# A hybrid decoder block on one core: low-weight products interleaved one by one with high-weight products

### What is the reference?

```python
h = rms_norm(x, g_mix[layer])
proj = h @ w_in[layer] + b_in[layer]
q, k, v, cb, cc, cx, ga, gc = jnp.split(proj, pts, axis=-1)
...
y_attn = sliding_window_attention(q, k, v, sinks[layer]) @ w_attn_o[layer]
y_conv = (cb * causal_short_conv(cc * cx, w_conv[layer])) @ w_conv_o[layer]
merged = jax.nn.sigmoid(ga) * y_attn + jax.nn.sigmoid(gc) * y_conv
x = x + merged @ w_out[layer]
h = rms_norm(x, g_ffn[layer])
x = x + moe_ffn(h, w_router[layer], b_router[layer], w_gate[layer], b_gate[layer],
                w_up[layer], b_up[layer], w_down[layer], b_down[layer])
return rms_norm(x, g_final)
```

### What does the change do?

In `project_both` the eight low-weight products of a half no longer follow its eight high-weight products; each follows the high-weight product of the same k. The wait for wL moves with them: it now stands behind the first high-weight product. The products, their operands and the bank are the same; the order of additions into the bank changes. `project_T`, `project` and `project_first` are not touched.

```diff
                     for k in range(KB):
                         pe.matmul(bank(b[m]).rearrange("p (x t) -> p x t", x=2), wH[:, par, m, k, :], both[:, :, k, :],
                                   start=(k == 0), stop=(k == KB - 1))
-                    pe.wait_ge((wL0_ready, wL1_ready)[m], n + 1)
-                    for k in range(KB):
+                        if k == 0:
+                            pe.wait_ge((wL0_ready, wL1_ready)[m], n + 1)
                         mm = pe.matmul(bank(b[m], 0, T), wL[:, par, m, k, :], both[:, 0, k, :], start=False, stop=(k == KB - 1),
                                        skip_group_check=True)
                     mm.then_inc(blocks_done, 1)
```

### Where does the old version spend its time?

The page is one execution under the profiler, slowest core; times in us unless marked ns, Lnnn a source line. Parts: engine busy times, 40 slices in busy tenths (PEclk is TensorE's granted clock), DMA queues, the critical chain, the costliest instruction groups (busy, mean ns, idle before and its releaser), DMA issues.

```text
span 1161.1 us, 14240 instructions
## 1 busy us (share of the span) xinstructions
PE 1120.4 (97%) x5623; PEld 522.9 (45%) x5623; DVE 359.9 (31%) x684; ACT 238.9 (21%) x426; POOL 26.9 (2%) x59
## 2 busy tenths in 40 slices
PE   8999999999999999999999999999999999999997
PEld 7888888973333333333333333333333333333332
DVE  6988897742111112112111111111111111111111
ACT  6676765421000000100010000000000000000002
POOL 2100000000000000000000000000000000000000
PEclk9999999999999999999999999999999999999999
DMA  9455749899999999999999999999999999999996
GB/s 295 157 175 169 263 143 350 298 407 428 428 427 434 427 430 432 427 432 430 430 432 430 435 433 432 432 426 433 429 432 433 427 437 433 432 430 424 430 423 244
DMA packets 62913, 447.44 MB, mean 385 GB/s; under 512 B 4649, under 2 KB 44933, under 8 KB 46501
## 3 DMA queue, kind: packets, MB, share of 16 engines
q1 hardware_dynamic: 62608, 446.93, 92.9%
q10 hardware_dynamic: 277, 0.12, 0.0%
HBM read 445.59 MB, written 1.05 MB: 385 GB/s over the span
## 4 chain that ended last, share of the span: by engine, by line
PE 75%; DMA 23%; ACT 0%; DVE 0%; issue 0%; POOL 0%; ACTq 0%; DVEq 0%; POOLq 0%
PE psum L831 42%; DMA ring<-in_w_up 20%; PE psum L540 10%; PE psum L544 5%; PE psum L845 4%; PE psum L761 4%; DMA ring<-in_w_down 3%; PE psum L560 2%; PE psum L769 1%; PE psum L858 1%; PE psum L797 1%; PE psum L610 0%; PE psum L852 0%; PE psum L600 0%; PE psum L526 0%; PE psum L874 0%
## 5 line engine op out<-in xcount | busy, mean ns | idle before, releaser
L831 PE MATMUL psum<-ring,work 128*64 128x512 f32 x3072 | 693.1, 601 | 27.0 <-DMA ring<-in_w_up 21.6
L831 PEld LDWEIGHTS psum<-ring,work 128*64 128x64 f32 x3072 | 217.6, 138 | 453.6 <-issue 406.0
L1522 DVE TENSOR_SCALAR work<-psum 128x512 f32<-128x512 f32 x32 | 22.1, 692 | 285.2 <-PE psum L831 285.2
L540 PE MATMUL psum<-hh,w 128*128 128x512 f32 x384 | 97.4, 395 | 0.0
L1266 DVE TENSOR_TENSOR w<-ring,w 128x1024 fp32r<-128x1024 f32 x74 | 90.4, 1264 | 8.6 <-ACT w L1015 8.3
L1527 DVE TENSOR_SCALAR work<-psum 128x512 f32<-128x512 f32 x32 | 22.1, 692 | 196.4 <-PE psum L831 196.4
L1175 ACT COPY work<-psum 128x512 f32<-128x512 f32 x32 | 18.8, 587 | 301.9 <-PE psum L858 301.8
L1015 ACT CAST w<-ring 128x1024 fp32r<-128x1024 f32 x74 | 74.2, 1049 | 28.3 <-PE psum L544 15.2
L1545 DVE TENSOR_TENSOR work<-psum,g2k 128x256 f32<-128x256 f32 x62 | 23.4, 419 | 168.7 <-PE psum L769 168.7
L540 PEld LDWEIGHTS psum<-hh,w 128*128 128x128 f32 x384 | 68.9, 189 | 15.0 <-ACT w L1015 1.3
L1184 ACT ACTIVATE work<-work 128x512 f32<-128x512 f32 x32 | 20.1, 630 | 230.4 <-DVE work L1522 230.4
(11 more groups left out here) (210 smaller groups left out, 688.5 us busy)
## 6 DMA issues: line engine op xcount, KB each, us to landing
ring<-in_w_gate SPq DMA_DIRECT2D x25, 4096.0 KB, 39.5
ring<-in_w_down SPq DMA_DIRECT2D x25, 4096.0 KB, 39.7
ring<-in_w_up SPq DMA_DIRECT2D x20, 4096.0 KB, 37.1
ring<-in_w_up SPq DMA_DIRECT2D x23, 2048.0 KB, 35.5
ring<-in_w_gate SPq DMA_DIRECT2D x13, 2048.0 KB, 13.1
ring<-in_w_in SPq DMA_DIRECT2D x25, 1024.0 KB, 5.1
ring<-in_w_down SPq DMA_DIRECT2D x8, 2048.0 KB, 13.3
ring<-in_w_down SPq DMA_DIRECT2D x10, 1024.0 KB, 37.4
```

Source lines behind the costliest of these rows:

```text
L540: pe.matmul(bank(b[m]).rearrange("p (x t) -> p x t", x=2), wH[:, par, m, k, :], both[:, :, k, :], start=(k == 0), stop=(k == KB - 1))
L831: mm = pe.matmul(to, src[:, k, :], moving, start=(bias_of is None and k == 0), stop=(k == KB - 1), tile_position=(0, 64 * h))
```

### How fast was the old version?

| what | value |
|---|---|
| time, median of 3 runs | 1161.87 us (1161.51 to 1163.4) |
| time of the profiled execution | 1162.93 us |
| its span | 1161.1 us |
| TensorE busy | 1120.4 us, 97% |
| VectorE busy | 359.9 us, 31% |
| ScalarE busy | 238.9 us, 21% |
| high-weight products (L540) | 10% of the chain that ended last |
| low-weight products (L544) | 5% of the chain that ended last |

### What happened to the run time?

Change in run time: +0.56%.

The kernel after takes 1168.94 us (median of 4 runs, 1168.44 to 1169.3) against 1161.88 us before (median of 4): 7.06 us more. Over all runs the ratio is 1.0056 with a 95% interval of 1.0044 to 1.0068, that is 5.1 to 7.9 us (the two medians alone give 1.0061). The forecast was 1168.5 us.

The account below looks back on a forecast made before the run. TensorE was taken to bound the loop and branches; four groups of heads at 1.35 us (5.4) plus 1.5 for the branches gave 6.9 us, taken as 6.6 after absorption: 1168.5 us, range 1163.5 to 1172.5.

Parts of the forecast that it names:

- Steps of TensorE: Loop and branches: a high-low pair of products costs 0.35 us whether runs alternate by eight or one; nothing counted.
- The counter-case: Alternation hides a weight load per long product, 0.01 us on 992 steps; kernel 1159 us; faster by over 0.2%: chance 0.08.
- x_conv, 0.8 us each: x_conv's first half, four groups of heads: TensorE wants wL at 71.94, ready 72.5; with weight load, about 0.8 us stall.
- Convolution gate, 0.55 us each: Convolution gate's first half, four groups of heads: about 0.7 us stall, cut to 0.55 because the first delay takes some.
- Branches, 1.5 us: Branches after the loop: two stalls of the same size as the loop's, 1.5 us as an estimate.
- Little absorbed later: End of branches: DMAs 0.68 busy, queue waits for buffers, so experts' weights start later too; 6.9 us becomes 6.6.

### Why was the prediction right?

**The main cause.** In each half of a projection TensorE multiplies the high part of the weights, then the low part wL, which VectorE computes. The change makes TensorE wait for wL 1.6 us earlier in each half, and in ten of 62 halves (x_conv and convolution gate in each of four groups of heads, two pieces of the attention branch aa) VectorE is not done by then. In the trace those ten stalls make 6.5 of the 7.03 us that are lost by the end of the branches. Moving only the wait, with the products left in the order of before, took 1169.15 us, 6.95 us more than the 1162.2 us of the kernel before on the same chip. Interleaving only where wL was ready took 1163.45 us there, 1.25 us more.

**Steps of TensorE: nearly right.** The prediction counted nothing for them, since the old order already shows both transitions (0.23 us from a high to a low start, 0.119 us from a low one on). In after, away from the stalls and from the first step behind other products, the two are 0.23 to 0.24 and 0.11 to 0.12 us. The counter-case, in which a weight load hidden under each long product saves 10 us, did not come about. What the prediction missed is small: interleaved halves added up to 0.05 us each, 0.56 us in the trace of after and 1.25 us in the medians of the kernel interleaved where wL was ready.

**x_conv, 0.8 us each: right.** Measured 1.17, 0.85, 0.70 and 0.82 us, mean 0.89. The reading was TensorE's start of the half plus one product, against VectorE's start plus half of its pair of subtractions (0.56 us late), and then 0.24 us for the weight load. In the group that was read VectorE was 0.67 us late in after; the restart cost 0.15 us (0.05 from the end of wL to the next start in each of the ten halves, and 0.10 more in the step behind it). The two misses cancel. The subtraction follows the rotation of q, which waits for q's own products; so this lateness comes back with every group, however late TensorE already is. Exchanging the rotation and this subtraction removed these four stalls and nothing else of the ten.

**Convolution gate, 0.55 us each: the size right, its reason mostly not.** The rows gave 0.7 us; the prediction took some of it off because the stall in x_conv delays TensorE and VectorE is not held as long. Measured 0.39, 0.45, 0.63 and 0.66 us, mean 0.53. But VectorE is held nearly as long, because it waits for what TensorE makes behind that stall. With the wait moved alone, wL ended 0.72 us behind the half's first product in groups two to four, exactly as in the trace of before, where x_conv does not stall; only in the first group did this fall, from 1.00 to 0.73 us. Those stalls were 0.56 to 0.57 us all the same, because 0.7 was too large to begin with: in the trace of before the step behind that first product takes 0.31 us and not 0.23, and the restart costs 0.15 us and not 0.24. That the mean came out close to 0.55 is partly luck. With x_conv's wL made earlier, so that x_conv did not stall, these stalls were 0.77 to 0.87 us, but there VectorE also waits 0.25 us for ScalarE on the way, so this does not show that a stall in x_conv shortens the next one.

**Branches, 1.5 us: too large.** Two pieces of aa stall, as counted, but for 0.41 and 0.39 us, 0.80 us together. The prediction took a stall's size from the loop. Reading these two from the trace of before would not have done better: there wL ends 0.27 and 0.85 us behind the new place of the wait, which with the restart makes 1.4 us. The 0.85 us shrank to 0.21 us in after. It had shrunk to 0.34 us in the kernel interleaved where wL was ready too, in which nothing stalls, so the first of the two stalls need not be the reason; it stays open.

**Little absorbed later: right as far as the runs can tell.** 6.5 us of stalls and 0.56 us of creep make 7.03 us up to the end of the branches, and the medians differ by 7.06 us; with an interval of 5.1 to 7.9 us, so close an agreement is chance. The experts' loads wait for buffers that these stages free; their DMA gap moved 6 us later with a share of 0.64 against 0.68, and TensorE was still 6.84 to 7.18 us behind at 625 us. From 650 us on TensorE itself waits for the weights, and it is 4.0 to 7.4 us behind in after: the transfers have moved back too. The 0.3 us that the prediction took off here are too few to be seen. That and the missing creep outweigh the excess in the branches, and the sum of 6.6 us came out 0.5 us short.

The Trainium skill, page "TensorE: Matmul & The Clock Gate", section "Step-by-step: what each phase is for", says that matmuls stay in program order and only weight loads are pulled ahead. The trace agrees as far as it goes: in the 0.95 us from the first high-weight product of x_conv to its low one no later high-weight product starts, though its operands are there. TensorE's granted clock stays at 1.00 (2.4 GHz) in the windows of the loop and the branches in both traces, so no part of the loss is the clock's.

### What carries over to other kernels?

When a reordering moves a consumer's wait, compare the producer's end with the new place of the wait, half by half. Done for all 62 halves in the trace of before, this names exactly the ten that stalled: in them wL ends 0.27 to 1.12 us too late for the new place, in the other 52 it is early, by as little as 0.12 us. The seven high-weight products between the old place and the new one had been hiding this lateness, and the trace of before shows no wait for it at all. TensorE had no idle time in these stages, so all ten stalls, 6.5 us, were still there when it left them. A stall need not shorten the next one: ask whether the late producer is held by the same delay. If an interleaved order is wanted, first move the producer's work ahead, and expect the next late producer to take back part of it; here 3.5 us were won and about 1.5 us lost again.

### What did the runs show of the hardware?

Alternating 512- and 256-column products did not keep one pace. A half of the old order took 2.79 us. Interleaved halves took about 2.77 us in some stretches and 2.82 in others, and a stretch kept its pace over several halves. In the second group of heads of after (slower) and the third (faster), matmul starts from the timelines:

```profile
88.00 0.28 PE L544 MATMUL psum<-hh,w 128*128 128x256 f32 x1
88.12 0.40 PE L540 MATMUL psum<-hh,w 128*128 128x512 f32 x1
88.36 0.28 PE L544 MATMUL psum<-hh,w 128*128 128x256 f32 x1
...
130.27 0.28 PE L544 MATMUL psum<-hh,w 128*128 128x256 f32 x1
130.39 0.39 PE L540 MATMUL psum<-hh,w 128*128 128x512 f32 x1
130.62 0.28 PE L544 MATMUL psum<-hh,w 128*128 128x256 f32 x1
```

From one low-weight product to the next it is 0.36 us in the first and 0.35 in the second; a pair of the old order takes 0.349. In the three interleaved kernels' traces the pace changes only at breaks of the stream (a stall, or other products in between), and not at every one. What sets it stays open; no run isolated it.

VectorE's pair of subtractions in the convolution gate takes 3.46 us in groups two to four, where elsewhere a pair takes 2.35. The long one is the second (2.33 us from 94.44 in after); a GpSimd subtraction of 1.28 us starts 0.03 us ahead of it (94.41). In the first group VectorE's pair keeps its 2.35 us, and GpSimd's subtraction takes 2.39 us instead. This was so before the change as well, and whether the one slows the other was not tried. It did not cause the stalls there: TensorE stalled for the first subtraction, which took 1.22 us.
